# Modulation rows of a two-layer encoder step: from TensorE products of rounded parts to float32 sums on VectorE, placed in the feed-forwards

**Profiler page.** How to read it: one execution, slowest core, us unless ns; L and a number is a source line. 1 busy time by engine, 2 the same in 40 slices (tenths; PEclk the granted TensorE clock), 3 DMA queues, 4 the chain that set the end, 5 groups by cost and what they waited for, 6 DMA issues and landing times.

```text
span 2724.4 us, 42898 instructions
## 1 busy us (share of the span) xinstructions
PE 2554.3 (94%) x19212; PEld 2421.6 (89%) x19212; DVE 1330.1 (49%) x1830; ACT 908.0 (33%) x1042; POOL 206.5 (8%) x184
## 2 busy tenths in 40 slices
PE   6899999899899899999979999998988998999997
PEld 3799999888799899999949998998878998999997
DVE  5654454455645543333375534545466546433333
ACT  6432333333322431222273323334233225222123
POOL 1100010111000200000111000111000003000001
PEclk9999999999899999999989999999998998999998
DMA  7553453311123322332275435533202323323321
GB/s 278 157 147 104 135 154 113 108 48 54 53 64 106 94 63 79 90 91 77 85 243 159 141 92 155 150 88 90 68 24 72 93 71 93 84 70 103 93 63 56
DMA packets 407302, 279.93 MB, mean 103 GB/s; under 512 B 10090, under 2 KB 379218, under 8 KB 406990
## 3 DMA queue, kind: packets, MB, share of 16 engines
q1 hardware_dynamic: 392083, 229.90, 29.1%
q0 software_dynamic: 11520, 41.95, 5.3%
q10 hardware_dynamic: 3515, 5.34, 0.6%
HBM read 273.74 MB, written 3.40 MB: 102 GB/s over the span
## 4 chain that ended last, share of the span: by engine, by line
PE 84%; DVE 7%; ACT 4%; DMA 2%; issue 1%; POOL 1%; ACTq 0%; SPq 0%; POOLq 0%; DVEq 0%
PE acc L506 74%; PE acc L531 3%; PE ps_mod L552 3%; DVE w_lo L1191 2%; ACT w_hi L853 2%; PE acc L787 2%; DMA raw<-in_w_ada 1%; PE ps_sum L673 1%; POOL h_lo L439 1%; DVE rstd L1223 1%; DVE rstd L1430 1%; ACT h_hi L895 0%; DVE tmp L1232 0%; PE ps_sum L597 0%; DMA x_in<-in_x_sample 0%
## 5 line engine op out<-in xcount | busy, mean ns | idle before, releaser
L506 PE MATMUL acc<-h_hi,w_hi 128*128 128x272 f32 x3648 | 1055.2, 289 | 8.9 <-DVE q L1421 3.6
L506 PE MATMUL acc<-h_lo,w_hi 128*128 128x272 f32 x3648 | 1053.8, 289 | 0.0
L506 PE MATMUL acc<-h_hi,w_lo 128*128 128x272 f32 x3648 | 1051.3, 288 | 0.0
L1191 DVE TENSOR_TENSOR w_lo<-raw,w_hi 128x2048 fp32r<-128x2048 f32 x256 | 585.8, 2292 | 418.9 <-ACT w_hi L853 418.7
L506 PEld LDWEIGHTS acc<-h_hi,w_hi 128*128 128x128 f32 x3648 | 689.9, 189 | 24.9 <-issue 13.8
L506 PEld LDWEIGHTS acc<-h_lo,w_hi 128*128 128x128 f32 x3648 | 689.7, 189 | 3.1
L506 PEld LDWEIGHTS acc<-h_hi,w_lo 128*128 128x128 f32 x3648 | 688.6, 189 | 0.0
L853 ACT ACTIVATE w_hi<-raw 128x2048 fp32r<-128x2048 f32 x256 | 487.8, 1907 | 347.9 <-PE acc L506 214.9
L506 PE MATMUL acc<-u_hi,w_hi 128*128 128x272 f32 x1408 | 410.6, 292 | 7.1 <-DVE u_lo L1182 7.1
L506 PE MATMUL acc<-u_hi,w_lo 128*128 128x272 f32 x1408 | 410.7, 292 | 0.0
L506 PE MATMUL acc<-u_lo,w_hi 128*128 128x272 f32 x1408 | 409.6, 291 | 0.0
(11 more groups left out here) (180 smaller groups left out, 2717.0 us busy)
## 6 DMA issues: line engine op xcount, KB each, us to landing
raw<-in_w_up SPq DMA_DIRECT2D x176, 512.0 KB, 5.1
ada_raw<-in_w_ada POOLq DMA_DIRECT2D x80, 512.0 KB, 4.2
raw<-in_w_in SPq DMA_DIRECT2D x72, 512.0 KB, 4.8
raw<-in_w_ada SPq DMA_DIRECT2D x64, 512.0 KB, 5.5
raw<-in_w_down SPq DMA_DIRECT2D x64, 384.0 KB, 4.2
raw<-in_w_down SPq DMA_DIRECT2D x64, 320.0 KB, 3.4
raw<-in_w_o SPq DMA_DIRECT2D x32, 256.0 KB, 2.9
raw<-in_w_pool_out SPq DMA_DIRECT2D x16, 256.0 KB, 3.0
```

Of the source, the lines that this page charges most:

```text
L506: last = mm(out, ws(a, kk), xs(b, kk), start=(kk == 0 and n == 0), stop=(kk == nk - 1 and n == 2))
L1191: dve.tensor_tensor(w_lo[p][:, :], raw[p][:, :], f(w_hi[p][:, :]), ALU.subtract).then_inc(w_split, 1)
```

**Timings so far.**

| | before |
|---|---|
| median of 3 runs | 2713.21 us (2711.66 to 2715.85) |
| profiled execution, its own time | 2726.23 us |
| its span in the profile | 2724.4 us |
| PE busy | 2554.3 us, 94% |
| DVE busy | 1330.1 us, 49% |
| ACT busy | 908.0 us, 33% |
| mean granted TensorE clock | 0.972 of 2.4 GHz |

**Reference program.**

```python
mod = (jax.nn.silu(c) @ w_ada + b_ada).reshape(B, N_MOD, 1, D)      # w_ada: 1024 x 9216 per layer
h = rmsnorm(x, norm_g[0]) * (1 + mod[:, 1]) + mod[:, 0]
x = x + 0.5 * mod[:, 2] * swiglu(h, w_up1, w_down1)                 # first feed-forward
h = rmsnorm(x, norm_g[1]) * (1 + mod[:, 4]) + mod[:, 3]
...                                                                 # pooling and retention branches
x = x + mod[:, 5] * (merged @ w_o)
h = rmsnorm(x, norm_g[2]) * (1 + mod[:, 7]) + mod[:, 6]
x = x + 0.5 * mod[:, 8] * swiglu(h, w_up2, w_down2)                 # second feed-forward
```

**Change tried.**

- Modulation chunks 0 to 3 of layer 0 (shift and scale of set 0) are made ahead of the first feed-forward, by PE, from float32 weights with float32 `silu(c)` (`c_by`, two columns): `direct_rows`, 16 quarters through a ring of three `ada_raw` slots, loaded by SP. No rounding. Their columns are turned by 16 transposes.
- All 32 other chunks are summed on DVE (`ada_rows`): for a quarter, the weights of each of two row blocks are multiplied by a scalar per partition and added to an accumulator `ada_acc` of 2 x 512, one for each request, so four instructions of 128 x 512. A *place* is an up unit's column half or a down unit; a quarter stands at each place (60 places a feed-forward). PE then adds over partitions by eight float32 matmuls a chunk, each with a 128 x 128 piece of `ada_acc` as stationary side and one column of ones moving (`mods`, line 507 of the kernel after), three places later.
- The chunks lie so: layer 0's last fourteen in its first feed-forward (56 places); layer 1's set 0 in layer 0's second feed-forward (24 places); layer 1's other twelve in its own first feed-forward (48 places). Between the layers no modulation is left.
- `raw`, `w_hi`, `w_lo` have two slots instead of four. SP no longer waits for `x_squared`; the first two up units of layer 0 are loaded right after the first three quarters. The large constants are loaded by ACT after `copy_rows` instead of at the start. The column sums wait for `ones_ok` instead of `c_parts`.

```diff
+RING = 3
+DIRECT = 16
+def moved(layer, stage):
+
+    first = {(0, 0): (0, 4), (0, 2): (1, 0), (1, 0): (1, CHUNKS)}.get((layer, stage))
+    if first is None:
+        return ()
+    last = CHUNKS if stage else 3 * CHUNKS
+    return tuple((first[0], c) for c in range(first[1], last))
+LATE = 3
...
+            def direct(n):
+
+                if n >= RING:
+                    sp.wait_ge(ada_used, n - RING + 1)
+                sp.dma_start(ada_raw[n % RING][:, :, :], ada_source(0, n // 4, n % 4)).then_inc(ada_first[n % RING], 16)
...
+            def bring(layer, stage):
+
+                for l, c in moved(layer, stage):
+                    for kp in range(4):
+                        slot = ada.n % RING
+                        pool.wait_ge(ada_used, ada.at(1 - RING))
+                        pool.dma_start(ada_raw[slot][:, :, :], ada_source(l, c, kp)).then_inc(ada_landed[slot], 16)
+                        ada.step()
...
+            def mods(todo, place):
+
+                n, behind = divmod(place - LATE - 3, 4)
+                if behind or not 0 <= n < len(todo):
+                    return
+                ada.step(4)
+                pe.wait_ge(ada_used, ada.at())
+                c = todo[n][1]
+                for g in range(2):
+                    for b in range(4):
+                        last = mm(mod_cols(c // CHUNKS, (c % CHUNKS) * 4 + b, 1)[:, 0, g:g + 1],
+                                  ada_acc[n % 2][:, g, b * P:(b + 1) * P], const[:, K_ONE:K_ONE + 1],
+                                  start=True, stop=True)
+                last.then_inc(mods_summed, 1)
...
+                        n = 4 * c + kp
+                        pe.wait_ge(ada_first[n % RING], 16 * (n // RING + 1))
+                        for e in range(2):
+                            last = mm((ps_misc, ps_mod)[c % 2][0:2, :], c_by[:, 2 * kp + e, :],
+                                      ada_raw[n % RING][:, e, :], start=(kp == 0 and e == 0),
+                                      stop=(kp == 3 and e == 1))
+                        last.then_inc(ada_used, 1)
...
+            def ada_rows(todo, place):
+
+                n, kp = divmod(place, 4)
+                if n >= len(todo):
+                    return
+                slot, to = ada.n % RING, ada_acc[n % 2]
...
+                for e in range(2):
+                    for g in range(2):
+                        by = c_by[:, 2 * kp + e, g:g + 1]
+                        if kp == 0 and e == 0:
+                            step(dve.tensor_scalar(to[:, g, :], ada_raw[slot][:, e, :], by, None, ALU.mult))
+                            continue
+                        if e:
+                            dve.wait_ge(dve_step, steps.at(-1))
+                        last = dve.scalar_tensor_tensor(to[:, g, :], ada_raw[slot][:, e, :], by, to[:, g, :],
+                                                        ALU.mult, ALU.add)
...
+            def due(todo, place):
+
+                if sets_due and place % 4 == 3:
+                    coefficients()
+                ada_rows(todo, place)
...
-                loops.repeat(CHUNKS // 2 - 1, lambda i: [split(p) for p in range(4)], unit=4)
-                split(0)
-                split(1)
-                coefficients(0, layer)
-                ffn(layer, 0, True, False)
+                ffn(0, moved(layer, 0), layer == 0, False)
```

More of the change, by code:

```diff
@@ L91, with __init__ @@
         SLOTS[step_] = len(SLOTS) % 2
-NONE = (None, None)
-SMALLS = ((0, 1), (2, 3))
+def moved(layer, stage):
[4 more added lines that the diff above has]
+    return tuple((first[0], c) for c in range(first[1], last))
+PLACES = 4 * HK + 2 * KD
+LATE = 3
 class Tally:
-    def __init__(self, each, start=0):
-        self.each, self.start, self.n = each, start, 0
+    def __init__(self, start=0):
+        self.n = start
     def at(self, more=0):
-        return self.start + self.n + more
+        return self.n + more
     def step(self, k=1):
         self.n += k
[L111 to L138, removed]
 def halves(ap):
@@ L408, in outs @@
                             rows(e, w_o, layer, 4 * mh, 4, i * 512 + e * 256, 256)
-                    loops.repeat(2, outs, unit=2)
+                    for i in range(2):
+                        outs(i)
                 ffn(layer, w_up2, w_down2)
-            loops.layers(layer_loads)
+            for layer in range(DEPTH):
+                layer_loads(layer)
             for t in range(TOK):
@@ L651, in ffn @@
-                    loops.repeat(KD // 2, two_down, unit=2, pair0=1, pair1=1)
+                    for n in range(KD):
+                        begin_unit()
+                        w = w_view((half + 1 + n) % 2, "p (k n) -> p k n", HK * P, k=HK)
+                        take(n % 2)
+                        for hf in range(2):
+                            last = product(acc[:, 2 * (n % 2) + hf, 0:HT], lambda a, kk: w[a][:, kk, :],
+                                           parts(u_hi, u_lo, hf), HK)
+                        done(n % 2, last)
+                        mods(todo, place + n)
@@ L990, in ffn @@
-                    end = half == 1 and last_stage
-                    turns = KD // 2 - (1 if end else 0)
-                    loops.repeat(turns, lambda i: [down(i * 2 + e, e) for e in range(2)], land0=1, land1=1,
-                                 pair0=1, pair1=1, squares=2 * half)
-                    if end:
-                        for e in range(2):
-                            down(KD - 2 + e, e, more=False)
+                    split(half)
+                    for n in range(KD):
+                        down_steps(n, n % 2, half == 1)
+                        if not (half == 1 and last_stage and n >= KD - 2):
+                            split((half + 1 + n) % 2)
@@ L1252, in make_h @@
                     last.then_inc(h_ready[0], 1)
-                    if kk == 2 and slot is not None:
-                        split(slot)
+                    if begin and kk in (2, 4):
+                        split(kk // 2 - 1)
                 odd_t.step(KD // 2)
@@ L1467, in gate_out @@
                         split(1)
-                    loops.repeat(4, gate_out, unit=2, pair0=2, pair1=2, steps=4)
+                    for i in range(4):
+                        gate_out(i)
                     def outs(i):
```

520 lines of the change are left out of this document (192 added, 328 removed).

**Estimate beforehand.** PE's own work (busy 94%) and the seam between the layers were taken as the bound; -91.3 - 41.9 + 57.3 + 1.3 - 5.5 = -80.1 us gave 2633.1 us, range 2608 to 2662.

**Outcome.** Change in run time: -2.8%.

Median of the kernel after: 2636.48 us (2635.09 to 2638.16, four runs), against 2713.93 (2711.66 to 2715.85, four runs) before: a ratio of 0.9715, 95% interval 0.9700 to 0.9729. The time fell by 77.4 us; 80.1 had been forecast. The profiled execution took 2635.26 us by its own time.

The account below looks back on a forecast made before the run.

Parts of the forecast that it names:

- Modulation out of the first feed-forwards, float32 sums in: Both first feed-forwards shrink to the unmodulated one, 91.3 us less; 32 chunk sums on PE add 57.3 us.
- the coefficients' 1.3: Tail of layer 0's first feed-forward: last set's coefficients stand between last split and reciprocal, 1.3 us more.
- the chunk's sum: PE's adding over partitions in feed-forwards: 16 records, 1.79 us a chunk, 57.3 us more for 32.
- the row with the full load: Basis for PE's sums: paired full weight loads start 0.112 us apart, chosen over small transposes at 0.061 us.
- cheap sums: Rival on PE's sums: loads follow at 0.061 us, 0.98 us a chunk, 2607 us; chance 0.10.
- dear sums: Rival on PE's sums: loads do not overlap, 3.0 us a chunk, 2672 us; chance 0.12.
- The seam between the layers: Between layer 0 and layer 1: no modulation left, so 55.4 us becomes 13.5, 41.9 us less.
- The start: Before layer 0's first products: earlier column sums, then sixteen quarters at the ring's pace; 5.5 us less.
- Half clock at the start: Rival: PE works the start's sparse quarters at half clock, start 22 us later than before, 2660 us; chance 0.06.
- DVE at nothing: The 128 quarters' sums on DVE in feed-forwards hide behind PE's products, 10.1 to 11.5 us against 12.9 a unit.
- The 13 us between profile and median: Timed median lies 13 us below the profiled 2726.2 us, so the forecast 2646.1 was lowered to 2633.1.
- The rule against the change: POOL-issued quarters: busy DVE blocks GpSimd's DMA descriptors, so landings would lengthen by some 0.3 to 0.8 us.

Follow-up runs that it names:

- the run with DVE at 96% there: Kernel after with four more DVE sums a quarter into a spare tile nobody reads; 2771.49 us, ratio 1.0206 to the kernel before.

**Why the prediction was right.**

- *Modulation out of the first feed-forwards, float32 sums in.* Forecast -20.5 and -24.2 for the two, +10.7 for layer 0's second one. Measured on the first profiles: -22.1, -25.7, +8.8; for the coefficients' 1.3 the short seam shows 1.1 (14.6 against 13.5). The term that was mis-sized is the chunk's sum, 1.79 us put, 1.70 measured (records 0.106 us apart, not 0.112): 57.3 should be 54.4. Had it been sized right, the sum would have read -83.0, further from the measured 77.4. The choice of the row with the full load over the small transposes was right, and the run with rounded parts bears it out; cheap sums (0.98) and dear sums (3.0) fall.
- *The seam between the layers.* -41.9 forecast, -41.6 measured. The run with that set between the layers gives 30 us of it back by another way of loading.
- *The start.* First products at 76.3 forecast, 75.42 measured; each piece of the sum held (sums from 23.5 for 23.95, quarters at 1.77 for 1.9, a landing of 4.6 for 4.2). Half clock at the start falls: the granted clock is 1.00 there. (The rival's price has a slip: a start 27.6 us longer than forecast makes -52.5, not -54.)
- *DVE at nothing.* Right, with its bound shown from both sides: one sum more a quarter costs nothing that can be measured, four cost 133 us. The forecast idle time ahead of `prod`, 1 to 2 us, was 2.2 to 3.9. DVE's busy time grew by 143 us where I had put 180 (its 512 sums are 335.6 us, not 358; the rest of the gap I have not looked for).
- *The 13 us between profile and median.* Taken off in the sum, and rightly: a second profile of the same kernel spans 10.2 us less. Against that second profile the terms come out as -4.9 for the start (forecast -5.5), -21.6, +8.8 and -24.4 for the feed-forwards (-20.5, +10.7, -24.2), -40.9 for the seam between the layers (-41.9) and +1.1 for the coefficients (+1.3), -81.9 in all; the stretches that the change doesn't touch make up the +1 to -80.8. Single ones of these move by 3 to 4 us either way (layer 0's middle 406.8 to 403.1, layer 1's 403.6 to 406.9), so that the total lies this close to 80.1 and to the timed 77.4 is partly luck; that each term has its size is not.
- *The rule against the change.* The median landing of a POOL quarter is 4.1 us, for 4.2 before, and its issue 0.72 as before, with DVE busy 70% of the first feed-forward (299.6 of 429.8 us) and also in the run with DVE at 96% there:

```profile
ada_raw<-in_w_ada POOLq DMA_DIRECT2D x128, 512.0 KB, 4.1
```

The delay of 0.3 to 0.8 us that the prediction estimated from the rule is not seen in these medians. The extra DVE work is mostly `scalar_tensor_tensor`. By the Trainium skill's page "SBUF — State Buffer", section "SBUF: two separate sides", an instruction with two SBUF inputs contends only with a GpSimd instruction that reads SBUF. So the medians do not contradict the page, and no run here tests a DVE full of copies.

**What to carry over.**

A reduction over partitions costs TensorE by the weight loads that carry the data (1.70 us for sixteen loads here), so sum on VectorE first, in float32, as long as the unit of work leaves VectorE room, and count that room unit by unit, not by busy share. Keep matmuls that move one column in short pieces (1.7 us here, where pieces of 3.6 cost another 2.4 on average), and put them into a wait that PE has anyway, where they are free. Don't count on them to keep the clock up there: it fell behind filled waits as behind empty ones. Take the difference between one profiled execution and the median as chance until the same kernel has been profiled twice.

**What the runs showed of the hardware that was not expected.**

- A 3.6 us piece of 128 x 128 loads with one column moving was followed by 3.3 us at a granted clock of 0.52, though PE's records leave no gap. Pieces of 3.6 us cost 2.4 us each on average, and one of them left the clock at 1.00. With the same matmuls in pieces of 1.7 us the clock was 1.00 over the whole first feed-forward.
- A wait of 1.77 us ahead of the down units was followed by 11 us at a mean granted clock of 0.84, part of it at 1.2 GHz, at some places and by 1.00 at others, in the same execution (219.77 and 435.74 us). With a 1.7 us piece of matmuls in the wait both came about as well.
- float32 and float32r weight loads of 128 x 128 both last 192 ns in such pieces, and follow each other in 0.106 and 0.111 us.
- The same kernel's profiled span was 2724.4 us once and 2714.2 us once.
